# Last pair's tokens kept in SBUF, h tiles moved between gates, and the last tile's tokens combined on VectorE

**Profile.** One profiled execution on the slowest core, in us unless ns is written; L12 is line 12 of the kernel. 1 busy time (PEld: TensorE's weight loads), 2 busy tenths in 40 slices (PEclk: granted clock), 3 DMA queues, 4 the chain that ended last, 5 costly groups with the idle time before them and its releaser, 6 DMA issues.

```text
span 1123.2 us, 15762 instructions; the slowest of 8 cores (1109.2 to 1123.2 us)
## 1 busy us (share of the span) xinstructions
PE 1093.6 (97%) x6260; PEld 955.8 (85%) x6260; DVE 761.6 (68%) x958; ACT 479.2 (43%) x716; POOL 309.5 (28%) x333
## 2 busy tenths in 40 slices
PE   8999999999999999999899999999998999999998
PEld 6898778888888888887688888898888999999996
DVE  2799888989899898877666678983444201424367
ACT  3973444444444444434443347662116211124365
POOL 1459336644456355110000003110014000301220
PEclk9999999999999999999999999999999999999999
DMA  8631265555654745457858866853319526978891
GB/s 203 231 129 39 85 154 121 151 127 150 134 144 108 172 110 161 101 126 219 245 162 234 268 206 189 257 193 113 123 51 311 176 73 221 334 257 272 297 307 75
DMA packets 70328, 197.41 MB, mean 176 GB/s; under 512 B 8235, under 2 KB 9643, under 8 KB 70254
## 3 DMA queue, kind: packets, MB, share of 16 engines
q1 hardware_dynamic: 51454, 140.52, 39.7%
q0 software_dynamic: 18800, 55.88, 19.0%
HBM read 159.93 MB, written 41.68 MB: 179 GB/s over the span
## 4 chain that ended last, share of the span: by engine, by line
PE 75%; DVE 9%; DMA 6%; POOL 4%; ACT 3%; issue 1%; SPq 0%; DVEq 0%; POOLq 0%; ACTq 0%
PE ps L979 18%; PE ps L981 18%; PE ps L980 18%; PE ps L1261 15%; DMA w_raw<-in_weights 3%; DMA w_corner<-in_weights 2%; DVE ring_lo L1856 2%; DMA h_f<-h_scratch 1%; PE ps L1038 1%; PE ps L1303 1%; DVE conv L1965 1%; PE ps L1015 1%; PE ps L1070 1%; DVE t_lo L1986 1%; POOL t_f L772 1%
## 5 line engine op out<-in xcount | busy, mean ns | idle before, releaser
L979 PE MATMUL ps<-a_hi,w_hi 128*128 128x512 f32 (+1 forms) x416 | 149.6, 360 | 0.1
L980 PE MATMUL ps<-a_lo,w_hi 128*128 128x512 f32 (+1 forms) x416 | 148.3, 356 | 0.0
L981 PE MATMUL ps<-a_hi,w_lo 128*128 128x512 f32 (+1 forms) x416 | 148.3, 356 | 0.0
L979 PE MATMUL ps<-ring_hi 128*128 128x512 f32 x308 | 122.1, 396 | 8.1 <-DVE ring_lo L1854 7.4
L980 PE MATMUL ps<-ring_lo,ring_hi 128*128 128x512 f32 x308 | 120.9, 393 | 0.0
L981 PE MATMUL ps<-ring_hi,ring_lo 128*128 128x512 f32 x308 | 120.8, 392 | 0.0
L1965 DVE SCALAR_TENSOR_TENSOR conv<-u_t,cols,conv 128x1023 f32<-128x1023 f32 x80 | 103.4, 1292 | 18.8 <-ACT conv L1546 17.2
L979 PE MATMUL ps<-t_hi,sum_hi 128*128 128x512 f32 x240 | 93.5, 389 | 0.9 <-DVE t_lo L1986 0.9
L981 PE MATMUL ps<-t_hi,sum_lo 128*128 128x512 f32 x240 | 93.4, 389 | 0.0
L980 PE MATMUL ps<-t_lo,sum_hi 128*128 128x512 f32 x240 | 93.4, 389 | 0.0
L979 PEld LDWEIGHTS ps<-a_hi,w_hi 128*128 128x128 f32 x416 | 78.6, 189 | 11.6 <-issue 0.3
(11 more groups left out here) (318 smaller groups left out, 2570.8 us busy)
## 6 DMA issues: line engine op xcount, KB each, us to landing
w_raw<-in_weights SPq DMA_DIRECT2D x94, 512.0 KB, 4.8
raw_more<-in_weights SPq DMA_DIRECT2D x48, 512.0 KB, 6.6
sum_scratch<-conv POOLq DMA_DIRECT2D x64, 256.0 KB, 4.1
w_own<-in_weights SPq DMA_DIRECT2D x32, 512.0 KB, 7.2
w_raw<-sum_scratch SPq DMA_DIRECT2D x44, 256.0 KB, 3.7
w_raw<-in_weights SPq DMA_DIRECT2D x44, 256.0 KB, 4.6
w_raw<-g_scratch SPq DMA_DIRECT2D x33, 256.0 KB, 3.7
g_scratch<-conv POOLq DMA_DIRECT2D x11, 512.0 KB, 5.6
```

The costliest lines, as they stand in the source:

```text
L979: mm(dst, lhs[0], rhs[0], start=start, stop=False, skip_group_check=more)
L980: mm(dst, lhs[0], rhs[1], start=False, stop=False, skip_group_check=more)
L981: return mm(dst, lhs[1], rhs[0], start=False, stop=stop, skip_group_check=more)
```

**Timings so far.**

| what | value |
|---|---|
| time, median of 3 runs | 1125.9 us (1125.01 to 1185.35) |
| the profiled execution | 1125.06 us, span of its slowest core (core 3) 1123.2 us |
| spans of cores 0 to 7 | 1112.9, 1120.2, 1114.2, 1123.2, 1109.2, 1116.9, 1120.7, 1112.2 us |
| TensorE (PE) busy | 1093.6 us, 97% of the span |
| VectorE (DVE), ScalarE (ACT), GpSimd (POOL) busy | 761.6, 479.2, 309.5 us |
| the chain that ended last | PE 75%, DVE 9%, DMA 6%, POOL 4%, ACT 3% |
| GpSimd's work on the last tile's tokens | from 110.46 to 120.03 us, six operations |
| the last pair's five stores issued | from 543.73 to 546.42 us |
| granted TensorE clock, core 3: 120 to 160, 505 to 600, 845 to 870 us | 0.96, 0.96, 0.93 |

**Computes.**

```python
def conv_glu(h, w_up, conv_w, conv_b, w_down):
    u = h @ w_up                                   # (1024, 1024) @ (1024, 2 * 2816)
    up = jnp.pad(u, ((0, 0), (CONV_WIDTH - 1, 0), (0, 0)))
    c = conv_b
    for tap in range(CONV_WIDTH):
        c = c + up[:, tap:tap + s] * conv_w[tap]
    gate, val = jnp.split(c, 2, axis=-1)
    return (jax.nn.silu(gate) * val) @ w_down      # (1024, 2816) @ (2816, 1024)

def reference(x, ...):
    for layer in range(2):
        h = rms_norm(x, gains[0])
        m = pool_mixer(h, ...) if layer == 0 else retention(h, ...)
        x = x + rms_norm(m, gains[1])
        h = rms_norm(x, gains[2])
        x = x + rms_norm(conv_glu(h, ...), gains[3])
    return x
```

**Change tried.** It has four parts. The gated tokens and sums of the last pair of the down product are read by ScalarE and VectorE from the `conv` tiles where they were made, in steps 10, 21 and 32, and no longer stored and loaded for those steps; the other three stores of this pair are issued after step 22 in place of step 11. VectorE combines the mixed tokens of the last tile, ahead of the classic slices' taps, and in the first Winograd slices (`CLASSIC` and `CLASSIC + 1`) its weight split and the gating of the slice before stand at other places. The h tiles are spread otherwise over the last key slice and the gates, and the third head's decay table is loaded after four h tiles and not ahead of them. The load of `gain_post` comes at the end of the third product.

```diff
-H_TILES = {("k", 7): (0, 1, 2, 3), ("gate", 0): (4,), ("gate", 1): (5,), ("gate", 2): (6,), ("gate", 3): (7,)}
+H_TILES = {("k", 7): (0, 1, 2), ("gate", 0): (3,), ("gate", 1): (4,), ("gate", 2): (5,), ("gate", 3): (6, 7)}
-LATE_STORES = 11
+LATE_STORES = 2 * KD

+def last_pair_kept(n):
+    return n in (KD - 1, 2 * KD - 1, 3 * KD - 1)

+        def tokens_of(n):
+            if not last_pair_kept(n):
+                return raw_of(DOWN0 + n)[:, 0:HALF]
+            return {KD - 1: conv[0][:, 0, HALF:], 2 * KD - 1: conv[1][:, 1, 0:HALF], 3 * KD - 1: conv[0][:, 1, HALF:]}[n]
+        def wait_last_tokens(eng, n):
+            if n == KD - 1:
+                eng.wait_ge(mult_done, FT - 1)
+            elif last_pair_kept(n):
+                eng.wait_ge(sums_made, sums_by(TOKEN_SUMS_STEP - 1) + 1)
...
# SyncE, load_step
-                sp.dma_start(raw[:, first_half], tokens).then_inc(full, 16)
+                if not last_pair_kept(n):
+                    sp.dma_start(raw[:, first_half], tokens).then_inc(full, 16)
...
# GpSimd
-            for t in range(TH, TT):
+            for t in range(TH, TT - 1):
                 combine_tokens(t)
                 pool.wait_ge(mult_done, i + 1)
+                if i == FT - 2:
+                    return
...
                     pool.wait_ge(slice_done, DOWN0 + LATE_STORES)
-                    pool.dma_start(sum_scr[2][j], odd[:, half0]).then_inc(sums_stored, 16)
                     pool.dma_start(sum_scr[4][j], odd[:, half1]).then_inc(sums_stored, 16)
-                    pool.dma_start(sum_scr[3][j], even[:, half1]).then_inc(g_stored[0], 16)
                     pool.dma_start(g_scr[i], src).then_inc(g_stored[1], 16)
                     pool.dma_start(sum_scr[1][j], even[:, half0]).then_inc(g_stored[1], 16)
...
+            pool.wait_ge(slice_done, DOWN0 + 3 * KD)
             pool.dma_start(gain_post[:, :], row(norm_gain[0, 3])).then_inc(gain_in, 16)
-            pool.wait_ge(slice_done, DOWN0 + 3 * KD)
...
-                if step == "scores" and j < HEADS - 1:
+                if step == "scores" and j < HEADS - 1 and j != 1:
                     load_decay(j + 1)
                         if t == TH:
+                            load_decay(2)
                             pool.wait_ge(slice_done, SLICE_OF[step, j] + 1)
...
# ScalarE, high_step; VectorE's low_step alike
+                wait_last_tokens(act, n)
                 if product in (1, 6, 7):
-                    run(hi[:, 0:HALF], raw[:, 0:HALF], ACT.Copy)
+                    run(hi[:, 0:HALF], tokens_of(n), ACT.Copy)
...
# VectorE
+            def combine_last_tile():
+                t = TT - 1
+                piece = slice((t - TH) * P, (t - TH + 1) * P)
+                low, high = slice(0, KH), slice(KH, KT)
+                of = [T_F[n][:, :, piece] for n in range(4)]
+                first_hi, first_lo = f32(a_cols(a_hi, t - TH)), f32(a_cols(a_lo, t - TH))
+                dve.wait_ge(x_stored[1], 16 * TH)
+                chain.mark(tt(of[T3], of[T3], f32(a_cols(a_lo, t))[:, low, :], ALU.subtract))
+                chain.mark(tt(of[T1], of[T1], first_lo[:, low, :], ALU.subtract))
+                chain.wait(1)
+                chain.mark(tt(of[T2], of[T3], first_hi[:, low, :], ALU.add))
+                chain.wait()
+                chain.mark(tt(of[T2], of[T2], first_lo[:, low, :], ALU.add))
+                chain.wait()
+                chain.mark(tt(of[T4], first_hi[:, high, :], of[T2], ALU.subtract))
+                chain.wait()
+                tt(of[T4], of[T4], first_lo[:, high, :], ALU.add).then_inc(t_sum, 1)
...
             split_w(3)
+            combine_last_tile()
             classic_taps(0, 0)
...
-                if CLASSIC < i < FT - 1:
+                if CLASSIC + 1 < i < FT - 1:
                     split_w(2 * i + 2)
...
-                if i > CLASSIC:
+                if i > CLASSIC + 1:
                     make_gated(i - 1)
...
                 tt(u_t[:, 1, HALF:], ps[:, quad_bank(i, 2), :], base, ALU.add).then_inc(quad_done, 1)
+                if i == CLASSIC + 1:
+                    split_w(2 * i + 2)
+                    make_gated(i - 1)
```

More of the change, by code:

```diff
@@ L223, in raw_loads @@
     product, _ = down_step(s - DOWN0)
-    return 1 + (product not in (6, 7)) + 2 * difference_made(s - DOWN0)
+    return (not last_pair_kept(s - DOWN0)) + (product not in (6, 7)) + 2 * difference_made(s - DOWN0)
 def raw_level(s):
@@ L501, in hybrid_trunk @@
         EVEN_STORES, ODD_STORES = 5 * 16, 3 * 16
-        ALL_EVEN, ALL_ODD = EVEN_STORES * (KD - 1) + 2 * 16, ODD_STORES * (KD - 1) + 2 * 16
+        ALL_EVEN, ALL_ODD = EVEN_STORES * (KD - 1), ODD_STORES * (KD - 1) + 2 * 16
+        ALL_SUMS = 32 * (KD - 1) + 16
         PRODUCTS = 6
@@ L698, in load_step @@
                           3: sum_scr[4][k]}[product]
-                if product == 1:
-                    sp.wait_ge(g_stored[0], EVEN_STORES * k + (64 if k < KD - 1 else 16))
+                if last_pair_kept(n):
+                    pass
+                elif product == 1:
+                    sp.wait_ge(g_stored[0], EVEN_STORES * k + 64)
                 elif product == 6:
-                    sp.wait_ge(sums_stored, 32 * k + (16 if k < KD - 1 else 32))
+                    sp.wait_ge(sums_stored, 32 * k + 16)
                 elif product == 7:
-                    sp.wait_ge(g_stored[0], EVEN_STORES * (k + 1) if k < KD - 1 else ALL_EVEN)
+                    sp.wait_ge(g_stored[0], EVEN_STORES * (k + 1))
                 elif product in (5, 4, 2):
@@ L707, in load_step @@
                 else:
-                    sp.wait_ge(sums_stored, 32 * k + 32)
-                sp.dma_start(raw[:, first_half], tokens).then_inc(full, 16)
+                    sp.wait_ge(sums_stored, 32 * k + 32 if k < KD - 1 else ALL_SUMS)
+                if not last_pair_kept(n):
+                    sp.dma_start(raw[:, first_half], tokens).then_inc(full, 16)
                 if n == 0:
@@ L792, in store_gated @@
                 pool.wait_ge(mult_done, i + 1)
+                if i == FT - 2:
+                    return
                 if i % 2 == 0:
                     pool.dma_start(g_scr[i][:, half1], src[:, half1]).then_inc(g_stored[0], 16)
-                    if i == FT - 2:
-                        return
                     pool.dma_start(sum_scr[3][j], src[:, half0]).then_inc(g_stored[0], 16)
@@ L880, in _ @@
             pool.wait_ge(g_stored[1], ALL_ODD)
-            pool.wait_ge(sums_stored, 32 * KD)
+            pool.wait_ge(sums_stored, ALL_SUMS)
             for q in x_stored:
@@ L1851, in low_step @@
                 dve.wait_ge(ring_hi_done, n + 1)
+                wait_last_tokens(dve, n)
                 if product in (1, 6, 7):
-                    tt(lo[:, 0:HALF], raw[:, 0:HALF], f32(hi[:, 0:HALF]), ALU.subtract)
+                    tt(lo[:, 0:HALF], tokens_of(n), f32(hi[:, 0:HALF]), ALU.subtract)
                     tt(lo[:, HALF:d], resident(product, k), f32(hi[:, HALF:d]), ALU.subtract).then_inc(ring_split, 1)
```

**Outcome.** Slower: a run takes 1.4% more time than it did.

The changed kernel took 1140.79 us (median of four, 1139.64 to 1143.34); its ratio to the kernel before is 1.0139, 95% interval 1.0097 to 1.0181: 1.4% slower. In every one of these four executions one to three pairs of cores had a mean TensorE clock of 0.96 to 0.97 where the other cores had 0.987 or more, and the ratio sets them against the two shortest executions of the kernel before, 1125.01 and 1125.9 us, while its other two took 1172.21 and 1185.35.

The account below looks back on a forecast made before the run. TensorE was taken to bound the kernel, busy 1093.6 of 1123.2 us, with gains only where it waits or runs at a lower clock: 1125.9 - 2.5 - 4 - 0.5 + 0.5 = 1119.4 us, 8 in 10 between 1112 and 1126.

Parts of the forecast that it names:

- the token order: Mixed tokens and classic slices: the sum goes ahead of a weight split and a gating, net gain 2.5 us.
- the down product: Its operand waits: two stores and three loads go, the rest come eleven steps later; gain counted for slowest core 4 us.
- the gates: Gate wait of 2.9 us: h tiles land earlier, decay table later, ScalarE copies as many tiles before the gate; gain 0.5.
- a loss of 0.5: Down product (product 5): later x tiles and gains crowd it, minus 0.5 us.
- strongest way to slower: Late decay table holds VectorE, six inserted operations starve TensorE by 3 us, down product waits unchanged: 1129; slower by over 2%: 0.01.
- the six operations that VectorE takes over: Last tile's mixed tokens, moved to VectorE ahead of the classic slices' taps: about 6.5 us.
- The price, read on one core: Down product: a corner load took 9.50 us with the last pair's five stores beside it, 4.53 before them.
- The half clock that was to be won back: After TensorE's wait for the VectorE sum: most of about 1.5 us at a lowered clock falls away.
- The 2.7 us at the sum: TensorE's wait for a VectorE sum held up behind other work; 2.4 of that wait were to fall away.
- The price of an operation beside GpSimd: VectorE's 128x512 operation takes 1.84 us while GpSimd runs beside it, alone 0.69.

**Why the prediction was wrong.**

The prediction put three gains (2.5 us at the token order, 4 at the down product, 0.5 at the gates) and a loss of 0.5 together and forecast 1119.4 us from 1125.9. The measurement was 1140.79, 1.4% slower.

- **The main cause of the measured outcome is TensorE's clock, not the work.** In each of the four executions of the changed kernel one to three pairs of cores (0 and 1, 2 and 3, and so on) ran at a lower granted clock. In the profiled one these were cores 2 to 5: from 936 to 1098 us they were granted 0.81 of the full 2.4 GHz, neither full clock nor the half level, and their last stage took 203.6 to 204.2 us against 178.0 to 179.1 on the other cores, which ended at 1109.3 to 1117.6 us. The cut costs 25 us, more than all the change was to bring.
- **The step that failed is the one that was not written down:** that every stretch runs at full clock but for what is near a wait. The prediction priced the half clock after waits and nothing else of the clock. Its strongest way to slower, 1129 us, was a late decay table, a TensorE starved for 3 us by the six operations that VectorE takes over, and unchanged waits in the down product. The starving came (3.15 us); but the down product's waits shrank, and where VectorE reads the decay table it waited no longer than before (16.6 to 18.3 us in all, core by core, after 17.4 to 20.0). The 25 us lie in none of these. The three times of the kernel before, 1125.01, 1125.9 and 1185.35, gave a sign: 60 us between executions of one program are not a wait in its profile. A range up to 1126 left that out.
- **Without the cut the kernel did become shorter, and the sum agrees partly by luck.** Where no core was cut the changed kernel took 1118.45 to 1122.06 us, the kernel before beside it 1121.85 to 1129.0: means of 1120.0 and 1126.6, 6.6 us less, where the sum was 6.5. But the mean span of cores without the cut fell by only 4.5 us (from 1117.3 to 1112.9), which is the down product alone. The rest is that the cores lie closer together: in executions without a cut the slowest ended 7.7 us behind the mean of its eight before and 4.9 after. The prediction counted no such gain, and which part brings it was not settled. On a chip where every execution of both kernels is cut the ratio was 0.9964 (0.9943 to 0.9985).
- **The down product, forecast at 4 us, was right in mechanism and size.** The waits for the operands' low parts came to 4.0 to 8.1 us in all, core by core, before and to 2.0 to 4.4 after, the longest single one went from 4.9 to 1.9, and the stage from its first to its last matmul went from 221.6 to 217.2 us in the mean of the cores. With this part alone, cores without the cut took 1112.1 us in the mean against 1117.3; with the part left out and the others kept, 1117.6 against 1117.8. The price, read on one core, holds on all eight: in the kernel before the corner load beside the stores, begun at 543.8 to 548.9 us, took 7.0 to 9.5 us, and those begun between 526 and 543 us 3.4 to 5.7; in the changed kernel no corner load begun after 525 us is in the chain of waits of any core. The stores are not all that makes such a load long, as one begun at 513.51 us in the changed kernel, when GpSimd issued none, took 8.83.
- **The token order, forecast at 2.5 us, brought no gain.** This is the term of the sum that failed. The prediction counted only how much later VectorE would come to the tokens' low parts, 1 us; measured on every core from the weight split ahead of the six operations, they began 19.6 us after it and 17.8 before, 1.7 later. It overlooked the next weight split, which stands ahead of them in VectorE's program: that one began 18.4 us after the same point and not 13.4, and TensorE needs its result for its first Winograd product, which comes ahead of the tokens. So the wait of 0.9 us became one of 3.15. The half clock that was to be won back only moved: before, six cores had 3.4 us of it after the wait for the sum; now seven have 3.4 to 6.8 us after the wait for the weight. The 2.7 us at the sum, which fell to 0.5 to 2.2, core by core, only paid for that. The up product ended at 500.7 to 506.0 us against 499.1 to 503.2, and with the old order put back the changed kernel took 1134.97 us against 1135.22 on the chip that cuts every execution.
- **The price of an operation beside GpSimd was close.** Three of the six operations took 1.77 us while GpSimd ran and the other three 0.69 after it had stopped, 7.3 us in all, against 6.5 forecast. The convolution taps, which read one operand from PSUM, took 1.27 each beside GpSimd in the kernel before and 1.30 after it; so here the operations with both operands in SBUF paid, and these did not. By the Trainium skill, "GPSIMD Engine Reference" (1. Specifications), VectorE and GpSimd share SBUF interfaces, with contention for operations in VectorE's two-port modes or with two SBUF inputs; the trace agrees, with these numbers.
- **The gates, forecast at 0.5 us:** their wait went from 1.1 to 3.9 us, core by core, to 2.0 on all eight, and the mean length of their stage stayed (175.2 and 175.3 us), while its longest went from 178.9 to 176.2. With their part undone and the others kept, executions without a cut took 1117.12 and 1120.72 us. With token order and gates but without the down product's part the ratio was 0.9981 (0.9964 to 0.9998), so the two together may be worth some 2 us at the slowest core; no gain of the gates alone is shown. The loss of 0.5 for loads that crowd the down product was not measured by itself.

What brings the cut is not settled. It is not the change alone: the kernel before had a cut pair in 15 of 34 executions on two chips with the long cut. A return of both cores of a pair from half clock is not needed: a core that had not been at half clock before was cut at 133 us, and with that half clock filled by matmuls of ones the cut came in three executions of four (none of these three was traced). The new wait at 122 us is not needed: with the down product's part alone, which keeps the old wait, the cut came in eight executions of eight. That the shorter down product makes it likelier is suggested and no more: kernels that have this part were cut in 6 of 9 executions on one chip and in 17 of 20 on another, kernels without it in 12 of 35 and in 10 of 17; but the changed kernel itself and the kernel before, side by side, were cut in 9 of 12 and 10 of 17. No step from that part to the clock was found. That all four executions of the changed kernel had a cut in the first measurement, and two of four of the kernel before took 46 us and more beyond the others, may be chance: with a cut in 9 of 12, as later, four of four is no rare case.

**What to carry to other kernels.**

Before a gain of half a per cent is read from times, look at each core's granted clock: if one pair of cores lies at 0.97 and the others at 0.99, compare the cores that are not cut, or executions without a cut, and let the range hold the other case when the times of the kernel before spread by more than the change is worth. Even a kernel with a cut in every execution can be read so: here 34 of its 64 core spans were free of it. When work is put ahead of others on an in-order engine, list everything behind it and who waits for each, not only the consumer that the change is meant for: here the weight split, not the tokens, held TensorE.

**What the hardware showed that was not expected.**

- The cut clock belongs to a pair of cores. In the first measurement both cores of a pair went to 0.81 within about 1 us of each other and came back together, at 936 to 1098 us, while the other pairs of the same die stayed at 1.00. The Trainium skill, "TensorE: Matmul & The Clock Gate" (Seeing it yourself), tells of a limit on peak current that takes a whole die to 13/16 of the clock, 81.2%, once a third core of the die runs dense matmuls, and holds it while the load lasts. The level agrees with the 0.81 here. The extent does not: pairs were cut alone, with the die's other pair at 1.00, and the long cut ended while TensorE was busy as before. By that rule all four cores of a die would have been at 0.81 in the matmul stages; they were at 1.00 for hundreds of us.
- The pace falls less than the clock. In the same 158 us of the down product a cut core made 602 matmuls and one at 1.00 made 692, a ratio of 0.87 where the clock's is 0.81.
- The shape of the cut differs between chips. On some it lasted some 160 us and was absent in many executions: it began at 133, 525 or 936 us in three profiled executions. On another it came in pieces of 3 to 15 us, 8 to 13 on a core, in the three kernels profiled there, among them around 545, 850, 940 and 960 us.
- An execution of the kernel before with two pairs at a mean clock of 0.81 to 0.84 took 1264.24 us, 12% more than the 1126.4 of those without a cut. One of these pairs, at 0.814, was cut nearly throughout.
